# Hybrid mLSTM and pooling decoder layer: pooling groups placed inside the mLSTM phase, weight casts issued earlier, a broadcast matmul in bf16

## The chip, the cores and the metric

The kernel runs on the 8 cores of one Trainium2 chip. Each core takes one prompt sequence of 2048 tokens and 16 of the 128 one-token samples; nothing passes between cores. The time is that of the slowest core, in microseconds (us) on the device, for one execution.

On a core five engines each work through a queue of their own in order: PE (matrix multiply), ACT (activations and copies), DVE (vector work), POOL (simple vector work; it also issues the DMAs that convert a data type), and SP (issues all other DMAs). A wait for another engine's result stops the whole queue behind it.

## The reference, cut to what matters

One layer. Its mixing part has two halves fed by one projection: an mLSTM and a pooling mixer; then an output projection and an MLP.

```python
z = einsum('bld,de->ble', hn, w_in)              # q, k, v, o, gates, u
# mLSTM, per chunk:
w = exp(dmat - m[..., None])
s = einsum('bhtd,bhsd->bhts', q, k) * w
num = a[..., None] * (q @ C0) + s @ v
den = a * (q @ n0) + sum(s, -1)
h = num / maximum(abs(den), exp(-m))[..., None]
C1 = aL * C0 + einsum('bhs,bhsd,bhse->bhde', wL, k, v)
h = rmsnorm(h, g_head) * sigmoid(o)
# pooling mixer, 4 groups of 128 channels, windows 2, 4, 8, 16:
pooled = (trailing window sum of u) / win - u
p_out = einsum('blgc,gcd->blgd', pooled, w_pool) * pool_scale
mix = concatenate([h, p_out], -1) @ w_out
# then x += ga1 * rmsnorm(mix); MLP with squared ReLU, hidden 4096
```

The samples run one step of the same from a given state: `C_s = aL * C + wL * outer(k, v)` for 16 states of 4 x 128 x 128 on each core.

## The kernel before, in words

The program is one long list of operations written out in Python. `P.op(engine, ..., reads, writes)` appends to the engine's queue, and `_deps` adds the waits: an operation waits for the last writer of each name that it reads, and for the last writer and all readers of each name that it writes. The order of the calls is therefore the order in each queue.

*Setup.* Four parts of the modulation matrix `w_ada` are loaded and multiplied (`do_mod`, L308). The float32 weights are converted to bf16 copies in DRAM (`wb_in`, `wb_out`, `wb_up`, `wb_dn`) by DMAs that POOL issues (`cast`, L349): 4096 KB each for the first part of `w_in`, for each half of `w_up` and for each half of `w_down`, and 2048 KB for `w_out`. A cast waits for the load called `adaload3`. Later loads of weight blocks into three slots (`load_block`, L227, on SP) wait for their cast.

*Four tiles* of 512 tokens. For each: a norm, the input projection (L465, L476), the mLSTM phase, the pooling groups, the output projection (L476), a norm, the MLP. The next tile's norm and weight loads are started during the second MLP matmul.

*The mLSTM phase* treats the tile in four chunks j of 128 tokens with four helpers. `pre(j)`: q k on PE (L705), the weights `w` on DVE (L710), ACT (L713) and DVE (L714), the decays `abc` on ACT (L717), then on POOL `qaT` (L720) and `kw` (L727), the last of which waits for an exp on ACT that waits for L724 on DVE. `num(j)`: eight matmuls on PE (L737, L738) and a copy on ACT (L741). `upd(j)`: four matmuls on PE into `cup` (L747), four state updates on DVE that read `cup` (L751), a copy on ACT (L755). `post_a(j)`: a square on ACT, a reduction and some small operations on DVE (L761 to L777), ending in four products (L782, L787). `post_b(j)`: transposes on PE (L797) and a copy on ACT into `hT` (L800). They are called in this order:

```python
pre(0); pre(1)
num(0); upd(0); post_a(0)
pre(2)
num(1); upd(1); post_a(1); post_b(0)
pre(3)
num(2); upd(2); post_a(2); post_b(1)
num(3); upd(3); post_a(3); post_b(2); post_b(3)
```

*The pooling groups* come behind it. Group g doubles a window sum g + 1 times on POOL (L828 from `uext`, L833 after that; buffers `tmpA` and `tmpB` in turn), subtracts on DVE (L840, into `kT`), multiplies on PE (L850) and copies on ACT into `hT` (L852). The output projection reads all of `hT`. In the last tile a transpose (L858) and four small stores on SP stand between the groups and the load of `w_out`.

*The sample mixer* runs in the first tile after its pooling groups. For each of 16 samples b (loop from L1007 on): the state has been loaded to one of four buffers (L1011, L1036; 256 KB), PE multiplies the state by q (L1015), spreads `v` of row b over 128 partitions by a matmul with a one-hot column of `ident` (L1020, float32) and does the same for the decay (L1023); DVE makes the new state in four operations (L1025 to L1032); SP stores it (L1033) and then issues the load of sample b + 4 into the same buffer, which waits until that store has landed. Only then comes the next store in SP's queue.

## Time and profile before

| | |
|---|---|
| time, median of 2 runs | 1672.97 us (1668.56 to 1677.37) |
| the profiled execution's own time | 1667.45 us |
| its span, slowest core (core 4) | 1665.9 us; the 8 cores 1653.2 to 1665.9 us |
| busy: PE / DVE / ACT / POOL | 63% / 29% / 25% / 12% of the span |
| mean granted TensorE clock, core 4 | 0.777 of full speed |

The span goes from the first to the last instruction; the 1.55 us between it and the execution's own time lie around it. A busy share is an average over all stages. What a change in one stage is worth has to be read in that stage, from the order of events there. Times in the rows below count from the span's start.

### The profile page before, as it was taken

To read this page: it belongs to the slowest core of one execution; us is meant where nothing else is said; L and a number is where in the kernel's file an instruction comes from. 1 tells how busy PE (TensorE), PEld (TensorE's weight loads), DVE (VectorE), ACT (ScalarE), POOL (GpSimd) and SP (SyncE) were. 2 spreads that over 40 slices of the span, in tenths; PEclk is the share of its full clock that TensorE was granted. 3 is DMA by queue.
4 is the path that set the end of the run, shared out by engine and by line. 5 is a ranking of instruction groups with operands and counts; after the bars stand their busy time and mean duration, and the time that the engine had idled before them with its cause. 6 is when DMAs were issued, how large, how long until landed. Compare 5 with 4: busy or idle time off the path is not lost.

```text
span 1665.9 us, 17890 instructions; the slowest of 8 cores (1653.2 to 1665.9 us)
## 1 busy us (share of the span) xinstructions
PE 1048.4 (63%) x5708; PEld 595.1 (36%) x5708; DVE 487.6 (29%) x864; ACT 415.2 (25%) x931; POOL 194.1 (12%) x206
## 2 busy tenths in 40 slices
PE   2426831239477897988314999841499984134995
PEld 0003310226122342873212468321246832112475
DVE  2002434225432212015543210554321055404202
ACT  0003232000041232122324331332433133304312
POOL 3000213000000120000230210023021001300200
PEclk9667965555688787998657999965799997556998
DMA  8996299994437116523501553350145340071441
GB/s 144 155 144 126 21 133 109 124 136 127 135 124 255 52 52 203 154 77 103 177 0 51 152 142 114 125 177 1 51 148 137 122 127 26 1 158 51 126 128 51
DMA packets 163657, 184.83 MB, mean 111 GB/s; under 512 B 4332, under 2 KB 115980, under 8 KB 163040
## 3 DMA queue, kind: packets, MB, share of 16 engines
q1 hardware_dynamic: 138352, 159.43, 32.4%
q0 software_dynamic: 25216, 24.27, 14.5%
q8 instruction: 49, 0.80, 0.2%
q14 instruction: 40, 0.33, 0.1%
HBM read 194.91 MB, written 37.63 MB: 140 GB/s over the span
## 4 chain that ended last, share of the span: by engine, by line
PE 49%; DVE 16%; DMA 14%; ACT 10%; issue 7%; POOL 2%; DVEq 1%; SPq 1%; ACTq 0%; POOLq 0%
PE mm L476 22%; PE mm L465 19%; PE mm L308 3%; DMA tmpB<-g_pre 3%; DMA C_s<-ysb 2%; ACT abc L717 2%; ACT junk L488 1%; PE mm L1020 1%; ACT junk L485 1%; DVE Cst L751 1%; DMA slot<-wb_out 1%; DMA xt<-x_p 1%; PE stp L1015 1%; DMA ysb<-sC 1%; DMA abc<-b_ada 1%
## 5 line engine op out<-in xcount | busy, mean ns | idle before, releaser
L465 PE MATMUL mm<-hT,slot 128*128 128x512 bf16 (+1 forms) x1472 | 349.0, 401 | 29.1 <-ACT qT L590 20.2
L476 PE MATMUL mm<-slot,arena 128*128 128x256 bf16 x2048 | 227.8, 274 | 11.5 <-ACT junk L528 5.0
L465 PEld LDWEIGHTS mm<-hT,slot 128*128 128x128 bf16 (+1 forms) x1472 | 148.4, 102 | 223.5 <-issue 69.9
L476 PEld LDWEIGHTS mm<-slot,arena 128*128 128x128 bf16 x2048 | 201.1, 99 | 39.6 <-issue 15.3
L476 PE MATMUL mm<-slot,hT 128*128 128x512 bf16 x640 | 147.4, 393 | 28.0 <-DMA slot<-wb_out 25.6
L909 POOL TENSOR_TENSOR arena<-tmpB 128x512 bf16<-128x512 f32 x64 | 66.6, 1041 | 606.2 <-ACT tmpB L905 596.6
L308 PE MATMUL mm<-slot,siluT_t 128*17 128x512 f32 x192 | 103.3, 699 | 38.2 <-DMA slot<-w_ada 37.2
L491 DVE TENSOR_TENSOR ysb<-ysb,GA 128x1024 f32<-128x1024 f32 x32 | 39.2, 1225 | 266.7 <-ACT junk L488 266.7
L476 PEld LDWEIGHTS mm<-slot,hT 128*128 128x128 bf16 x640 | 64.0, 101 | 111.8 <-issue 41.9
L909 DVE TENSOR_TENSOR arena<-tmpA 128x512 bf16<-128x512 f32 x64 | 44.3, 692 | 190.4 <-ACT tmpA L905 190.4
L429 PE MATMUL mm<-ident,ysb 128*128 128x128 f32 x160 | 30.8, 371 | 80.0 <-DVE ysb L421 78.9
L925 ACT ACTIVATE ysb<-mm 128x256 f32<-128x256 f32 x64 | 24.5, 384 | 189.8 <-PE mm L476 189.8
L905 ACT ACTIVATE tmpA<-mm 128x512 f32<-128x512 f32 (+1 forms) x80 | 41.1, 514 | 90.0 <-PE mm L465 88.4
L905 ACT ACTIVATE tmpB<-mm 128x512 f32<-128x512 f32 (+1 forms) x80 | 41.2, 515 | 83.9 <-PE mm L465 77.8
L308 PEld LDWEIGHTS mm<-slot,siluT_t 128*17 128x17 f32 x192 | 20.2, 110 | 113.4 <-issue 113.0
L1015 PE MATMUL stp<-arena,ysb 128*128 128x1 f32 x128 | 29.7, 353 | 49.1 <-DMA ysb<-sC 49.1
L622 POOL TENSOR_TENSOR GO<-tmpA,ghbc 128x512 bf16<-128x512 f32 x8 | 10.2, 1269 | 427.6 <-DVE tmpA L621 427.6
L429 PEld LDWEIGHTS mm<-ident,ysb 128*128 128x128 f32 x160 | 28.3, 201 | 83.0 <-issue 83.0
L311 DVE TENSOR_TENSOR htok<-mm,abc 17x512 f32<-17x512 f32 x12 | 8.1, 678 | 138.9 <-PE mm L308 89.8
L1015 PEld LDWEIGHTS stp<-arena,ysb 128*128 128x128 f32 x128 | 28.5, 327 | 49.6 <-issue 49.4
L410 ACT ACTIVATE junk<-xt 128x512 bf16<-128x512 f32 x20 | 12.6, 629 | 116.2 <-DMA xt<-x_p 110.4
L850 PE MATMUL mm<-kT,wpool_b 128*128 128x512 bf16 x16 | 9.5, 595 | 48.0 <-DVE kT L840 35.0
(296 smaller groups left out, 1153.2 us busy)
## 6 DMA issues: line engine op xcount, KB each, us to landing
slot<-wb_up SPq DMA_DIRECT2D x16, 2048.0 KB, 12.5
slot<-wb_dn SPq DMA_DIRECT2D x16, 2048.0 KB, 11.1
slot<-w_ada SPq DMA_DIRECT2D x12, 2048.0 KB, 13.4
slot<-wb_in SPq DMA_DIRECT2D x8, 2048.0 KB, 9.5
xt<-x_p SPq DMA_DIRECT2D x16, 512.0 KB, 8.4
wb_up<-w_up POOLq DMA_DIRECT2D x2, 4096.0 KB, 73.8
wb_dn<-w_down POOLq DMA_DIRECT2D x2, 4096.0 KB, 89.2
slot<-wb_out SPq DMA_DIRECT2D x4, 2048.0 KB, 14.2
```

What stands on the lines that cost most here:

```text
L308: ins = e.matmul(bk[0:NM, :], lhsT=siluT[:, k, :], rhs=wv[:, k, :], start=(k == 0), stop=(k == 7))
L429: ins = e.transpose(out=bk[:, j * 128:(j + 1) * 128], in_=c.ysb(j)[:, k * 128:(k + 1) * 128], identity=ident[:, :])
L465: ins = e.matmul(bk[0:M, 0:c.nt], lhsT=wv[:, k, col0:col0 + M], rhs=rhs_hT[:, k, 0:c.nt], start=(k == 0), stop=(k == K - 1))
L476: ins = e.matmul(bk[0:Pn, 0:ncol], lhsT=lhs_hT[:, k, j * Pn:(j + 1) * Pn], rhs=wv[:, k, col0:col0 + ncol], start=(k == 0), stop=(k == K - 1))
L485: P.op("act", lambda e, j=j: e.activation(out=junk[0:Pn, :], in_=c.ysb(j)[:, 0:512], func=AF.Square, accum_out=c.sm[0:Pn, 8 + j:9 + j]), r ...
L488: P.op("act", lambda e, j=j: e.activation(out=junk[0:Pn, :], in_=c.ysb(j)[:, 512:1024], func=AF.Square, accum_out=c.sm[0:Pn, c.ssb + j:c.s ...
L491: P.op("dve", lambda e, j=j: e.tensor_tensor(out=c.ysb(j), in0=c.ysb(j), in1=c.GA[gi][0:Pn, :], op=ALU.mult), reads=[c.yname(j), c.ganame[ ...
L717: P.op("act", lambda e, h=h: e.activation(out=abc[:, h, :], in_=mubc[:, h, 1 + c0:1 + c0 + 128], func=AF.Exp, scale=-1.0, bias=mubc[:, h, ...
L905: P.op("act", lambda e, c=c, bk=bk, rt=rt: e.activation(out=rt[:, 0:c.nt], in_=bk[:, 0:c.nt], func=AF.Relu), reads=[bkn], writes=[rn])
L909: P.op(eng, lambda e, c=c, fb=fb, m=m, rt=rt: e.tensor_tensor(out=c.fT[:, fb * 8 + m, 0:c.nt], in0=rt[:, 0:c.nt], in1=rt[:, 0:c.nt], op=AL ...
L925: P.op("act", lambda e, c=c, j=j, cb=cb, bk=bk: e.activation(out=c.ysb(j)[:, cb * 256:(cb + 1) * 256], in_=bk[0:c.Pn, 0:256], func=AF.Copy ...
L1015: ins = e.matmul(stp[:, h * NS + b:h * NS + b + 1], lhsT=Cb[:, h, :], rhs=qTs[:, h, b:b + 1], start=True, stop=True)
```

## The change

Three edits.

1. The pooling group becomes a function `pool_group`. In tiles 1 to 3 its four calls (`pg(0)` to `pg(3)`) stand between the calls of the mLSTM phase; the window sums use part of the MLP's buffer `arena` (name `fT`), and the subtraction writes directly into `hT`. In tile 0 the groups stay behind the phase, as before.
2. The four casts of `w_up` and `w_down` are issued right behind that of `w_out`, in setup. Before, those of `w_up` stood ahead of tile 0's mLSTM phase and those of `w_down` behind it.
3. The matmul that spreads `v` takes a bf16 copy of the 16 x 16 identity (`identb`, made once on POOL) and a bf16 copy of `v` (`vb`, made once on ACT).

```diff
         cast("c_out", two(WB["w_out"]), two(W["w_out"]))
+        cast("c_up0", WB["w_up"][:, 0:2048], W["w_up"][:, 0:2048])
+        cast("c_up1", WB["w_up"][:, 2048:4096], W["w_up"][:, 2048:4096])
+        cast("c_dn0", two(WB["w_down"])[0:1024, :], two(W["w_down"])[0:1024, :])
+        cast("c_dn1", two(WB["w_down"])[1024:2048, :], two(W["w_down"])[1024:2048, :])
...
+        def pool_group(g, bufs, tgt, tname, first_tile):
+            win = 2 ** (g + 1)
...
+            while sh < win:
+                dstt, dn = bufs[bi]
+                if cur is None:
+                    P.op("pool", lambda e, sh=sh, dstt=dstt: e.tensor_tensor(
+                        out=dstt[:, sh:528], in0=uext[:, g, sh:528], in1=uext[:, g, 0:528 - sh], op=ALU.add),
+                        reads=["uext"], writes=[dn])
+                else:
+                    ct, cn = cur
+                    P.op("pool", lambda e, sh=sh, dstt=dstt, ct=ct: e.tensor_tensor(
+                        out=dstt[:, 2 * sh - 1:528], in0=ct[:, 2 * sh - 1:528], in1=ct[:, sh - 1:528 - sh], op=ALU.add),
+                        reads=[cn], writes=[dn])
...
+            P.op("dve", lambda e, ct=ct: e.scalar_tensor_tensor(
+                out=tgt(g), in0=ct[:, 16:528], scalar=1.0 / win, in1=uext[:, g, 16:528], op0=ALU.mult, op1=ALU.subtract),
+                reads=[cn, "uext"], writes=[tname])
...
+            bk, bkn = nextmm()
+            P.op("pe", lambda e, bk=bk: e.matmul(bk[:, :], lhsT=wpool_b[:, g, :], rhs=tgt(g), start=True, stop=True),
+                 reads=["wpool_b", tname], writes=[bkn])
+            P.op("act", lambda e, bk=bk: e.activation(out=hT[:, 4 + g, :], in_=bk[:, :], func=AF.Identity, scale=pscol[:, g:g + 1]),
+                 reads=[bkn, "pscol"], writes=["hT"])
...
-            if i == 0:
-                cast("c_up0", WB["w_up"][:, 0:2048], W["w_up"][:, 0:2048])
-                cast("c_up1", WB["w_up"][:, 2048:4096], W["w_up"][:, 2048:4096])
...
+            abufs = [(ar32[:, 0:528], "fT"), (ar32[:, 1024:1552], "fT")]
+            pg = (lambda g: pool_group(g, abufs, lambda g: hT[:, 4 + g, :], "hT", False)) if i >= 1 else (lambda g: None)
             pre(0)
             pre(1)
+            pg(0)
             num(0); upd(0); post_a(0)
             pre(2)
+            pg(1)
             num(1); upd(1); post_a(1); post_b(0)
             pre(3)
+            pg(2)
             num(2); upd(2); post_a(2); post_b(1)
+            pg(3)
             num(3); upd(3); post_a(3); post_b(2); post_b(3)
...
             if i == 0:
-                cast("c_dn0", two(WB["w_down"])[0:1024, :], two(W["w_down"])[0:1024, :])
-                cast("c_dn1", two(WB["w_down"])[1024:2048, :], two(W["w_down"])[1024:2048, :])
-            for g in range(4):
...
+                for g in range(4):
+                    pool_group(g, [(tmpA, "tmpA"), (tmpB, "tmpB")], lambda g: kT[:, g, :], "kT", True)
...
+    vb = arena[0:NS, 14848:15360]
+    P.op("act", lambda e: e.activation(out=vb, in_=zs[:, 1024:1536], func=AF.Copy), reads=["zs"], writes=["vb"])
...
+        selbb = identb[:, b:b + 1].to_broadcast([NS, 128])
         bkv, bkvn = nextmm()
-        P.op("pe", lambda e, selb=selb, bkv=bkv: e.matmul(bkv[:, :], lhsT=selb, rhs=v, start=True, stop=True),
-             reads=["ident", "zs"], writes=[bkvn])
+        P.op("pe", lambda e, selbb=selbb, bkv=bkv: e.matmul(bkv[:, :], lhsT=selbb, rhs=vb, start=True, stop=True),
+             reads=["identb", "vb"], writes=[bkvn])
```

What the order of the calls makes of the queues is shown at three places. A line number is that of the kernel named: the mLSTM phase stands 37 lines further down in the changed kernel, and the pooling group's L828, L833, L840, L850 and L852 are L583, L588, L595, L605 and L607 there.

DVE's queue in tile 1, from the end of `pre(2)` (L724) to the start of `post_a(1)` (L761), before:

```order
L722 COPY sm<-abc 128x4
L724 TENSOR_TENSOR sm<-ucol,mubc 128x4
L751 SCALAR_TENSOR_TENSOR Cst<-Cst,sm,cup 128x129 x4
L761 TENSOR_REDUCE sm<-tmpB 128x4
L762 TENSOR_SCALAR sm<-ysb 128x4
```

The same place after the change:

```order
L759 COPY sm<-abc 128x4
L761 TENSOR_TENSOR sm<-ucol,mubc 128x4
L595 SCALAR_TENSOR_TENSOR hT<-arena,uext 128x512
L788 SCALAR_TENSOR_TENSOR Cst<-Cst,sm,cup 128x129 x4
L798 TENSOR_REDUCE sm<-tmpB 128x4
L799 TENSOR_SCALAR sm<-ysb 128x4
```

The group's subtraction (L595) now stands ahead of the state update `Cst`; before, all four subtractions stood behind the last product of `post_a(3)`.

PE's queue at the same place, from the last matmul of `num(0)` to the first ones of `num(1)`, before:

```order
L738 MATMUL nump<-vtok,STb 128x129
L747 MATMUL cup<-vtok,kw 128x129 x4
L705 MATMUL stp<-qT,kT 128x128 x4
L737 MATMUL nump<-Cbf,ysb 128x129
L738 MATMUL nump<-vtok,ysb 128x129
```

After the change:

```order
L775 MATMUL nump<-vtok,STb 128x129
L784 MATMUL cup<-vtok,kw 128x129 x4
L742 MATMUL stp<-qT,kT 128x128 x4
L605 MATMUL mm<-hT,wpool_b 128x512
L774 MATMUL nump<-Cbf,ysb 128x129
L775 MATMUL nump<-vtok,ysb 128x129
```

The group's matmul (L605) stands ahead of the matmuls of `num(1)`, and these ahead of the `cup` matmuls of `upd(1)`.

POOL's queue in tile 1, from `pre(3)` (its `qaT` and `kw` go to the second buffers, in `ysb`) on, before:

```order
L720 TENSOR_TENSOR ysb<-qT,abc 128x512
L727 TENSOR_TENSOR ysb<-ktok,sm 128x512
L828 TENSOR_TENSOR tmpA<-uext 128x527 x2
L833 TENSOR_TENSOR tmpB<-tmpA 128x525
L828 TENSOR_TENSOR tmpA<-uext 128x527
```

After the change, from the end of `pre(2)` on:

```order
L764 TENSOR_TENSOR kw<-ktok,sm 128x512
L583 TENSOR_TENSOR arena<-uext 128x527
L588 TENSOR_TENSOR arena<-arena 128x525
L757 TENSOR_TENSOR ysb<-qT,abc 128x512
L764 TENSOR_TENSOR ysb<-ktok,sm 128x512
```

The adds of group 1 stand behind `kw` of `pre(2)` and ahead of POOL's part of `pre(3)`; before, all adds stood behind `pre(3)`.

## Rows read from the trace of the kernel before

**Rows 1.** Page, part 4: shares of the chain that ended last, by engine.

```profile
PE 49%; DVE 16%; DMA 14%; ACT 10%; issue 7%; POOL 2%; DVEq 1%; SPq 1%; ACTq 0%; POOLq 0%
```

**Rows 2.** Timeline, tile 1's pooling groups: start us, duration us, instruction [idle before it].

```profile
859.50 0.60 ACT L800 ACTIVATE hT<-mm 128x512 bf16<-128x512 f32 x1 [2.99 <-PE mm L797]
...
861.44 1.51 DVE L840 SCALAR_TENSOR_TENSOR kT<-tmpB,uext 128x512 bf16<-128x512 f32 x1 [2.72 <-POOL tmpB L833]
863.09 1.06 POOL L833 TENSOR_TENSOR tmpB<-tmpA 128x525 f32<-128x525 f32 x1 [0.69 <-DVE kT L840]
...
864.29 1.05 POOL L833 TENSOR_TENSOR tmpA<-tmpB 128x521 f32<-128x521 f32 x1
865.59 0.69 DVE L840 SCALAR_TENSOR_TENSOR kT<-tmpA,uext 128x512 bf16<-128x512 f32 x1 [2.64 <-POOL tmpA L833]
...
866.64 0.59 PE L850 MATMUL mm<-kT,wpool_b 128*128 128x512 bf16 x1 [2.71 <-DVE kT L840]
...
874.27 15.41 PE L476 MATMUL mm<-slot,hT 128*128 128x512 bf16 x64 [1.09 <-ACT hT L852]
```

**Rows 3.** Timeline, tile 1's mLSTM phase: the events around upd(0) to upd(3).

```profile
817.19 1.71 DVE L751 SCALAR_TENSOR_TENSOR Cst<-Cst,sm,cup 128x129 f32<-128x129 f32 x4
...
818.24 1.04 POOL L727 TENSOR_TENSOR ysb<-ktok,sm 128x512 bf16<-128x512 bf16 x1
...
819.88 0.27 PE L737 MATMUL nump<-Cbf,ysb 128*128 128x129 bf16 x1 [3.25 <-ACT Cbf L755]
...
820.70 0.64 PE L747 MATMUL cup<-vtok,ysb 128*128 128x129 bf16 x4
...
829.57 1.71 DVE L751 SCALAR_TENSOR_TENSOR Cst<-Cst,sm,cup 128x129 f32<-128x129 f32 x4
...
830.64 1.04 POOL L727 TENSOR_TENSOR kw<-ktok,sm 128x512 bf16<-128x512 bf16 x1
...
842.02 1.71 DVE L751 SCALAR_TENSOR_TENSOR Cst<-Cst,sm,cup 128x129 f32<-128x129 f32 x4
...
843.09 1.04 POOL L727 TENSOR_TENSOR ysb<-ktok,sm 128x512 bf16<-128x512 bf16 x1
...
849.88 1.70 DVE L751 SCALAR_TENSOR_TENSOR Cst<-Cst,sm,cup 128x129 f32<-128x129 f32 x4
```

**Rows 4.** Timeline of PE and of SP's queue, end of tile 3's mixer.

```profile
1459.89 1.06 PE L858 MATMUL mm<-ident,uext 128*15 128x128 f32 x4
...
1463.81 0.37 SPq L227 DMA_DIRECT2D slot<-wb_out  x1
```

**Rows 5.** Windows (engine busy time and count, PEclk, DMA share, GB/s); issues and landings of casts.

```profile
160.00:180.00 20.00, 20.00 (x93) 8.69 (x92) 4.99 (x6) 4.27 (x8) 0.00 (x0) 1.00 0.01 2
...
L349 POOL DMA_DIRECT2D wb_up<-w_up x2: 2519/2545/2571, 194.2 to 196.7; - x2
...
L349 POOL DMA_DIRECT2D wb_dn<-w_down x2: 1568/1595/1622, 258.9 to 260.5; - x2
...
DMA to landing us min/median/max: 71.7/89.2/106.8
```

**Rows 6.** Chain of waits in order of time, sample loop: start us, length us, what.

```profile
323.29 18.89 DMA C_s<-ysb
342.70 20.90 DMA C_s<-ysb
```

**Rows 7.** Timeline of the sample loop late in its course: SP's queue and PE.

```profile
396.28 1.87 PE L1015 MATMUL stp<-arena,ysb 128*128 128x1 f32 x8
...
398.07 2.07 PE L1020 MATMUL mm<-arena,ident 16*128 16x512 f32 x2
...
400.06 0.37 SPq L1036 DMA_DIRECT2D ysb<-sC  x1
400.29 1.87 PE L1015 MATMUL stp<-arena,ysb 128*128 128x1 f32 x8
...
403.86 0.37 SPq L1036 DMA_DIRECT2D ysb<-sC  x1
```

More of the change, by code:

```diff
@@ L192, in build_nc @@
         htok = sb("htok", [128, 512])
-        ident = sb("ident", [128, 128]); mbig = sb("mbig", [128, 128]); ghbc = sb("ghbc", [128, 128])
+        identb = sb("identb", [NS, NS], BF16); ident = sb("ident", [128, 128]); mbig = sb("mbig", [128, 128]); ghbc = sb("ghbc", [128, 128])
         wpool_b = sb("wpool_b", [128, 4, 128], BF16); pscol = sb("pscol", [128, 4])
@@ L234, in build_nc @@
              reads=["ident"], writes=["ident"])
+        P.op("pool", lambda e: e.tensor_copy(out=identb[:, :], in_=ident[0:NS, 0:NS]), reads=["ident"], writes=["identb"])
         P.op("pool", lambda e: e.memset(mbig[:, :], 0.0), writes=["mbig"])
@@ L558, in early_prenorm_b @@
                         reads=[bkn, "modT0", "modT1"], writes=["hT"])
-        SAMPLE_ARENA = ["zs", "hist0", "hist1", "hist2", "hist3", "qTs", "wkTs", "qCs", "abcs", "n0s", "call", "sil"]
+        SAMPLE_ARENA = ["vb", "zs", "hist0", "hist1", "hist2", "hist3", "qTs", "wkTs", "qCs", "abcs", "n0s", "call", "sil"]
         zs = ar32[0:NS, 0:2568]
@@ L568, in build_nc @@
         n0s = ar32[0:NS, 7680:7680 + 512]
+        def pool_group(g, bufs, tgt, tname, first_tile):
+            win = 2 ** (g + 1)
+            cur = None
+            sh = 1
+            bi = 0
+            while sh < win:
[9 more added lines that the diff above has]
+                        reads=[cn], writes=[dn])
+                cur = bufs[bi]
+                bi ^= 1
+                sh *= 2
+            ct, cn = cur
+            P.op("dve", lambda e, ct=ct: e.scalar_tensor_tensor(
+                out=tgt(g), in0=ct[:, 16:528], scalar=1.0 / win, in1=uext[:, g, 16:528], op0=ALU.mult, op1=ALU.subtract),
+                reads=[cn, "uext"], writes=[tname])
+            if first_tile:
+                ot, on = bufs[bi]
+                P.op("dve", lambda e, ct=ct, ot=ot: e.tensor_tensor(out=ot[:, 0:16], in0=ct[:, 16:32], in1=invcnt[:, g, :], op=ALU.mult),
+                     reads=[cn, "invcnt"], writes=[on])
+                P.op("dve", lambda e, ot=ot: e.tensor_tensor(out=tgt(g)[:, 0:16], in0=ot[:, 0:16], in1=uext[:, g, 16:32], op=ALU.subtract),
+                     reads=[on, "uext"], writes=[tname])
+            bk, bkn = nextmm()
[3 more added lines that the diff above has]
+                 reads=[bkn, "pscol"], writes=["hT"])
         pref = None
@@ L942, in sample_mixer @@
     onec, stp = g("onec"), g("stp")
+    identb, arena = g("identb"), g("arena")
+    vb = arena[0:NS, 14848:15360]
+    P.op("act", lambda e: e.activation(out=vb, in_=zs[:, 1024:1536], func=AF.Copy), reads=["zs"], writes=["vb"])
     hT_s, pooledT_s, wpool_b, pscol = g("hT_s"), g("pooledT_s"), g("wpool_b"), g("pscol")
```

35 lines of the change are left out of this document (removed).

## The prediction

> **What bounds the kernel now.** I read the chain of waits first: PE holds 49% of it, but DVE, DMA and ACT hold 16%, 14% and 10% [rows 1], so there are stages with other limits, and the change touches two of them. The timeline then shows what each is. From the first `pre` of a tile to its output projection, DVE and ACT hand work to each other and PE only serves them; behind that comes the pooling tail, POOL, DVE, PE, ACT in turn [rows 2, 3]. In the sample loop of tile 0 the first stores take 18.89 and 20.90 us [rows 6], while POOL's casts are still in flight; later a sample takes 4.01 us [rows 7].
>
> **Edit 1, what it removes.** In tile 1 the last copy of `post_b(3)` ends at 860.10, and the output projection starts at 874.27, because it also waits for the four groups [rows 2]. With the groups gone it could start about 0.25 us after that copy, so 13.9 us earlier. Tile 2 has the same pattern. In tile 3 the projection waits for a load of `w_out` that SP issues at 1463.81 behind stores, which wait for the transposes at 1459.89 [rows 4]; these stand behind the groups too, and move up by about the same. Three tiles: 41.7 us.
>
> **Edit 1, what it adds.** The queues run in order, and that decides here. `pg(1)` stands between `pre(2)` and `num(1)`. Its adds can't start before `kw` of `pre(2)` has left POOL. Its subtraction on DVE waits for the adds, and the state update L751 of `upd(1)` stands behind it. Its matmul on PE waits for the subtraction, and behind it stand `num(1)` and the `cup` matmuls, which L751 needs as well. Before, those matmuls were done long before DVE came to L751; now they lie in its chain. From the end of the last add to the start of L751:
> - add to subtraction 0.25 (864.29 + 1.05 to 865.59), subtraction 0.69, to PE 0.36, the matmul 0.59 [rows 2];
> - `num` and `cup` from 819.88 to 821.34, 1.46 [rows 3]; back to DVE 0.2, an estimate from the 0.25 above.
>
> Sum 3.55 us. An add takes 1.06, and one that follows another starts 1.20 after it (863.09 to 864.29) [rows 2]. So, with the ends of `kw` and the starts of L751 of before [rows 3]:
> - `pg(0)`, one add: 819.28 + 1.06 + 3.55 = 823.89; L751 was at 817.19: 6.7 us late.
> - `pg(1)`, two: 831.68 + 2.26 + 3.55 = 837.49 for 829.57: 7.9 us.
> - `pg(2)`, three: 844.13 + 3.46 + 3.55 = 851.14 for 842.02: 9.1 us.
> - `pg(3)` stands behind `post_a(2)`. Its four adds (4.7 us) start after the subtraction of `pg(2)` and end while DVE is still in `post_a(2)`; no wait for POOL. But the subtraction, the matmul, `num(3)` and `cup` stand ahead of L751 at 849.88: 0.69 + 0.36 + 0.59 + 1.46 + 0.2 + a gap of 0.1 = 3.4 us.
>
> Nothing takes these up: after L751 come the copy to `Cbf`, the square, the reduction and the products, each waiting for the one before. 27.1 us a tile, 81.3 in three. The copies to `hT` on ACT (0.6 to 0.7 each) fall into its waits, where `Cst` is late, and cost nothing; without that cover 12 of them would cost 8 us. Net of edit 1: 81.3 - 41.7 = **+39.6 us**. Bounds: if DVE and PE had half of the waits covered by something I don't see, 0; if the adds of `pg(3)`, which run beside `upd(2)`, also held DVE for their 4.7 us, 39.6 + 14 = 54. I see an L840 of 1.51 us for 0.69 beside an add [rows 2], but no such thing in L751, which took 1.71 with POOL's `kw` beside it and 1.70 without [rows 3], so I take none.
>
> **Edit 2, the casts.** They run one after the other in POOL's DMA queue. Before, the queue was empty from about 160 (the DMA share of 160 to 180 is 0.01) until POOL issued the `w_up` casts at 194.2; the last `w_down` cast, issued at 260.5, landed 106.8 later, at 367.3 [rows 5]. After, the queue goes on at 160 without the gap of 34 us. Up to 160 it was never empty, so loads and casts compete as before, and the end moves to about 333. POOL's own time for the four issues, some 8 us [rows 5], falls into its idle stretch ahead of the first `GO` product; it costs nothing, and at most these 8 us if it didn't.
>
> What that is worth is read in the sample loop. Its first loads, from 299, still meet the casts. The first store was issued at 323.29 and took 18.89, the next 20.90 [rows 6]; SP's queue holds all later loads behind them. With the casts over at 333, I take the first store to land 3.4 us later, at 336.5 (later turns from one load's issue through a store to the next load take 3.80, 400.06 to 403.86 [rows 7]: 3.4 for the store and 0.37 to issue the load). Loads of samples 4 to 15 follow in turns of 3.80: the last at 336.5 + 11 x 3.80 = 378.3, where it was at 403.86: 25.6 us. Bounds: casts that end 6 us later leave 20; casts that are over before the loop starts give about 50.
>
> **Edit 3.** The float32 matmul takes 2.07 us in its two passes [rows 7]; the nearest bf16 one of 512 columns is L850 with 0.59 [rows 2]. 16 x 1.48 = 24 us of PE. But SP's turn of 3.80 us stands beside PE's 4.01 [rows 7], so nearly all of that ends in a wait for loads. What remains is the tail: sample 15's matmuls started at 400.29 + 2 x 4.01 = 408.3, 4.4 us after its load was issued, and would start 1.1 earlier and end another 1.4 earlier: 2.5 us. The copy `vb` is one ACT operation of about 0.6, made while ACT is idle; `identb` is tiny. I put both at 0, at most 1.
>
> **Sum**, against the profiled execution's own time: 1667.45 + 39.6 - 25.6 - 2.5 = **1679 us**. The median of the two runs lies 5.5 higher, so a fresh median may lie up to that above the sum. Two effects of 28 and 40 us, each some 2% and of opposite sign, leave no change that a measurement of this kernel can tell from none (2%, 33 us).
>
> **The rivals.**
> - *The groups really hide.* If something lets DVE and PE pass the group's steps (adds that are early, an order that I misread), edit 1 gives its 41.7: 1667.45 - 41.7 - 28.1 = 1598 us. For it speaks that POOL is idle for some 10 us in each chunk; against it, that `kw` comes late in that chunk and the adds stand behind it [rows 3]. The Trainium skill, Perfetto Trace Analysis, section Optimization Strategy, says that stages with different limits may gain from being interleaved; by that rule this rival would be the forecast. The rows speak against it, since here both stages run through DVE and PE in a chain. Chance 0.11.
> - *The casts end before the loop.* Then its stores never take 19 us: 1667.45 + 39.6 - 52 = 1655 us. It needs four casts of 4096 KB in 139 us from 160; from 194.2 to 367.3 they took 173 us [rows 5], with the loop's transfers beside them. Chance 0.10.
> - *The casts don't end earlier, slower than before.* If the hoisted casts run slower beside tile 0's own loads and stores by as much as the gap gives, the stores of the loop stay at 19 to 21 us, edit 2 is worth nothing, and only the tail of 2.5 is left: 1667.45 + 39.6 - 2.5 = 1705 us. It decides if the last cast lands after about 363. For it: casts, loads and stores use the same DMA engines; against: the stretch from 160 to about 180 held no other traffic [rows 5]. Chance 0.11.
>
> **Chances and range.** Forecast 0.68, rivals 0.11, 0.10, 0.11. The range takes in the second rival's 1655, the first one's half way (edit 1 at 15 instead of 39.6) and nearly all of the way to the third, with some us for the scatter of the two runs: 1648 to 1704. Faster by over 2% needs under 1640: the first rival and a little of a half-hidden edit 1, 0.13. Slower by over 2% needs over 1706: half of the third rival and part of the upper bound of edit 1, 0.12. Within 2%: 0.75.
>
> **What will show it.** In tiles 1 to 3 the group's subtraction should wait for POOL three times and L751 start about 2.5 us behind it; the stretch from a tile's first L710 to its output projection should grow by some 13 us. The last cast should land near 333, the first store of the loop take about 14, the others 3 to 4, and the turn stay at 3.8, with PE waiting for loads. If `num` and `cup` aren't late, or a cast lands after 350, I am wrong in edit 1 or edit 2.

## The result and the profile after

The changed kernel takes 1712.21 us (median of 11 runs, 1704.28 to 1753.79), the kernel before on the same chip 1678.22 us (10 runs). The ratio is **1.0205, 95% interval 1.0173 to 1.0238**: slower by about 2%, some 34 us, where 1679 us had been forecast against the profiled execution's 1667.45 us, 11.5 more. The profiled execution took 1700.22 us, 32.8 more than that of before; its slowest core is core 7, its span 1698.7 us.

First the page of the kernel after, its shares of the chain that ended last by engine. It answers to [rows 1].

```profile
PE 43%; DVE 15%; issue 14%; ACT 9%; DMA 8%; another core or an unknown queue 5%; POOL 4%; DVEq 1%; SPq 1%; ACTq 0%; POOLq 0%
```

DMA fell from 14% to 8%, but most of that isn't edit 2's doing. The chain now runs back through POOL's casts into setup, where one wait of 92.58 us, up to the cast of `w_out`, is put to "another core or an unknown queue"; these are the 5%. Before, the chain's longest DMA pieces in its first 129 us summed to 96 us. What counts is that "issue" doubled from 7% to 14%. "issue" is time in which an engine stands still and no semaphore event says why. The timeline of the kernel after shows where, with POOL and PE in tile 0; columns are start us, duration us, instruction, and in brackets the idle time before it with its releaser.

```profile
109.31 1.05 POOL L350 DMA_DIRECT2D wb_out<-w_out  x1 [93.12 <-DMA slot<-w_ada]
110.36 5.04 POOL L350 DMA_DIRECT2D wb_up<-w_up  x2
131.28 1.57 POOL L350 DMA_DIRECT2D wb_dn<-w_down  x1 [15.88 <-issue]
218.77 1.57 POOL L350 DMA_DIRECT2D wb_dn<-w_down  x1 [85.92 <-issue]
220.35 1.27 POOL L662 TENSOR_TENSOR GO<-tmpA,ghbc 128x512 bf16<-128x512 f32 x1
...
222.46 1.87 PE L481 MATMUL mm<-slot,hT_s 128*16 128x512 bf16 x4 [39.72 <-ACT tmpA L657]
...
277.47 1.16 POOL L757 TENSOR_TENSOR qaT<-qT,abc 128x512 bf16<-128x512 bf16 x1 [45.48 <-ACT abc L754]
```

POOL in the kernel before, the first `GO` product and the first `qaT`:

```profile
181.77 1.27 POOL L622 TENSOR_TENSOR GO<-tmpA,ghbc 128x512 bf16<-128x512 f32 x1 [67.50 <-DVE tmpA L621]
...
225.49 1.16 POOL L720 TENSOR_TENSOR qaT<-qT,abc 128x512 bf16<-128x512 bf16 x1 [26.24 <-ACT abc L717]
```

POOL issues four casts in 24 us and then stops for 85.92 us in front of the fifth. No semaphore is named. Behind it in POOL's queue stands the first `GO` product, which ran at 181.77 before and runs at 220.35 now. ACT can't refill `tmpA` until it has run, and PE, which needs ACT to empty its banks, stands idle for 39.72 us. The landings tell what POOL waited for (DMAs of two tensors, us from issue to landing; the second fence is the list of issues of the stretch 200 to 230 us).

```profile
L350 POOL DMA_DIRECT2D wb_up<-w_up x2: 2524/2528/2532, 110.4 to 112.9; - x2
...
DMA to landing us min/median/max: 108.1/119.3/130.6
```

```profile
wb_dn<-w_down POOLq DMA_DIRECT2D x1, 4096.0 KB, 112.9
```

The first half of `w_up`, issued at 110.4, landed 108.1 later, at 218.5; POOL went on at 218.77. On all eight cores POOL went on 0.3 to 0.4 us after this landing. The stop of 15.88 us ahead of the third large cast is of the same kind: a cast of `w_in`, issued in setup at 13.33, landed 117.6 later, at 130.9, and POOL went on at 131.28. The last cast, issued at 218.77, landed 112.9 later, at 331.7; 333 had been forecast.

So the casts are over before the sample loop, but the loop begins late. SP's queue at the loop's first loads, before:

```profile
299.38 10.52 SPq L1011 DMA_DIRECT2D ysb<-sC  x4
```

SP's queue and PE in the loop, kernel after:

```profile
351.64 2.04 SPq L1021 DMA_DIRECT2D ysb<-sC  x4
...
360.56 0.39 SPq L1044 DMA_DIRECT2D C_s<-ysb  x1
363.10 0.37 SPq L1047 DMA_DIRECT2D ysb<-sC  x1
...
406.08 0.37 SPq L1047 DMA_DIRECT2D ysb<-sC  x1
...
399.26 0.60 PE L1031 MATMUL mm<-arena,identb 16*128 16x512 bf16 x1
...
401.23 1.84 PE L1025 MATMUL stp<-arena,ysb 128*128 128x1 f32 x8 [1.14 <-DMA ysb<-sC]
```

The first loads of the loop went out at 351.64 (299.38 before, 52 later), as late as `qaT` of the first chunk (277.47 for 225.49 us). No store takes 19 us any more [rows 6]: eleven turns from 363.10 to 406.08, 3.91 each. The last load stands at 406.08, before at 403.86 [rows 7]: the loop got shorter by what it started later. The bf16 matmul takes 0.60 in place of 2.07, and PE then waits about 1 us a sample for its load.

Up to tile 1's first chunk little is won or lost: on the two slowest cores it starts at 805.24 and before at 805.73 (medians of the eight cores 794.8 and 800.5). The kernel before:

```profile
805.73 1.72 DVE L710 SCALAR_TENSOR_TENSOR tmpA<-mubc,ucol,mbig 128x128 f32<-128x128 f32 x4 [5.96 <-DMA mubc<-muscr]
```

The loss comes behind it. Timeline of tile 1 in the kernel after, at its first chunk, around `pg(0)` and at the end; it answers to [rows 2, 3].

```profile
805.24 1.72 DVE L747 SCALAR_TENSOR_TENSOR tmpA<-mubc,ucol,mbig 128x128 f32<-128x128 f32 x4 [5.75 <-DMA mubc<-muscr]
...
818.97 1.06 POOL L583 TENSOR_TENSOR arena<-uext 128x527 f32<-128x527 f32 x1
820.14 0.69 DVE L595 SCALAR_TENSOR_TENSOR hT<-arena,uext 128x512 bf16<-128x512 f32 x1 [3.15 <-POOL arena L583]
821.08 0.59 PE L605 MATMUL mm<-hT,wpool_b 128*128 128x512 bf16 x1 [10.95 <-DVE hT L595]
...
822.33 0.64 PE L784 MATMUL cup<-vtok,kw 128*128 128x129 bf16 x4
...
823.08 1.71 DVE L788 SCALAR_TENSOR_TENSOR Cst<-Cst,sm,cup 128x129 f32<-128x129 f32 x4 [2.25 <-PE cup L784]
...
843.19 1.71 DVE L788 SCALAR_TENSOR_TENSOR Cst<-Cst,sm,cup 128x129 f32<-128x129 f32 x4 [2.24 <-PE cup L784]
...
864.05 1.71 DVE L788 SCALAR_TENSOR_TENSOR Cst<-Cst,sm,cup 128x129 f32<-128x129 f32 x4 [2.14 <-PE cup L784]
...
874.95 1.71 DVE L788 SCALAR_TENSOR_TENSOR Cst<-Cst,sm,cup 128x129 f32<-128x129 f32 x4 [2.35 <-PE cup L784]
...
885.34 1.01 PE L481 MATMUL mm<-slot,hT 128*128 128x512 bf16 x2 [1.00 <-ACT hT L837]
```

Read it downwards from 818.97 to 823.08: add, subtraction, matmul, `num`, `cup`, state update, each released by the one above, with 10.95 us of idle PE ahead. The tail is gone: 10.4 us from the last one to the output projection, where it was 24.4. The table gives the mixer of each tile from its first weights operation on DVE to the output projection, in us:

| | tile 1 | tile 2 | tile 3 | sum against before |
|---|---|---|---|---|
| before | 68.5 | 67.4 | 95.3 | |
| after | 80.1 | 79.5 | 103.1 | +31.4 |

These 31.4 are nearly all of the 32.8 us.

### The profile page after: what moved, and what is told of

Same layout as the page of the kernel before. It is cut to its first block, busy times and chain, and to the rows that moved or that the text cites. A ratio compares the mean times of both kernels' runs of the same rounds, so it can differ in the third digit from the quotient of the medians.

```text
span 1698.7 us, 17797 instructions; the slowest of 8 cores (1658.7 to 1698.7 us)
## 1 busy us (share of the span) xinstructions
PE 1020.0 (60%) x5692; PEld 590.3 (35%) x5692; DVE 487.1 (29%) x864; ACT 416.5 (25%) x932; POOL 193.7 (11%) x207
## 3 DMA queue, kind: packets, MB, share of 16 engines
q0 software_dynamic: 25216, 24.27, 14.6%
## 4 chain that ended last, share of the span: by engine, by line
PE 43%; DVE 15%; issue 14%; ACT 9%; DMA 8%; another core or an unknown queue 5%; POOL 4%; DVEq 1%; SPq 1%; ACTq 0%; POOLq 0%
PE mm L481 20%; PE mm L470 18%; PE mm L309 2%; DMA C_s<-ysb 2%; DMA tmpB<-g_pre 2%; ACT abc L754 2%; ACT junk L493 1%; ACT junk L490 1%; DVE Cst L788 1%; DVE tmpA L747 1%; DMA mubc<-muscr 1%; DMA slot<-wb_out 1%; DVE tmpB L661 1%; DMA slot<-wb_dn 1%
## 5 line engine op out<-in xcount | busy, mean ns | idle before, releaser
L481 PE MATMUL mm<-slot,arena 128*128 128x256 bf16 x2048 | 227.8, 274 | 17.6 <-DMA slot<-wb_dn 9.7
L470 PEld LDWEIGHTS mm<-hT,slot 128*128 128x128 bf16 (+1 forms) x1472 | 148.2, 102 | 228.5 <-issue 74.3
L481 PE MATMUL mm<-slot,hT 128*128 128x512 bf16 x640 | 149.1, 397 | 24.4 <-DMA slot<-wb_out 22.2
L309 PE MATMUL mm<-slot,siluT_t 128*17 128x512 f32 x192 | 98.9, 675 | 36.4 <-DMA slot<-w_ada 35.5
L605 PE MATMUL mm<-hT,wpool_b 128*128 128x512 bf16 x12 | 7.0, 584 | 163.5 <-DVE hT L595 163.5
L434 PE MATMUL mm<-ident,ysb 128*128 128x128 f32 x160 | 30.9, 373 | 78.8 <-DVE ysb L426 77.8
L605 PEld LDWEIGHTS mm<-hT,wpool_b 128*128 128x128 bf16 x12 | 1.3, 104 | 166.5 <-issue 166.5
```

The lines of the kernel that those rows point to most:

```text
L309: ins = e.matmul(bk[0:NM, :], lhsT=siluT[:, k, :], rhs=wv[:, k, :], start=(k == 0), stop=(k == 7))
L434: ins = e.transpose(out=bk[:, j * 128:(j + 1) * 128], in_=c.ysb(j)[:, k * 128:(k + 1) * 128], identity=ident[:, :])
L470: ins = e.matmul(bk[0:M, 0:c.nt], lhsT=wv[:, k, col0:col0 + M], rhs=rhs_hT[:, k, 0:c.nt], start=(k == 0), stop=(k == K - 1))
L481: ins = e.matmul(bk[0:Pn, 0:ncol], lhsT=lhs_hT[:, k, j * Pn:(j + 1) * Pn], rhs=wv[:, k, col0:col0 + ncol], start=(k == 0), stop=(k == K - 1))
```

## The experiments

Each kernel was timed beside the kernel before on its own chip. The kernel before differs between chips by up to 16 us (1672.97 to 1688.7), so ratios count, and stretches are compared inside a stage, on the slowest core of each trace. A "mixer" is the stretch of the table above. "The groups" are edit 1, "the casts" edit 2.

**1. The groups alone.** The changed kernel with edits 2 and 3 undone:

```diff
-        cast("c_up0", ...); cast("c_up1", ...); cast("c_dn0", ...); cast("c_dn1", ...)   # setup
+            if i == 0: cast("c_up0", ...); cast("c_up1", ...)    # stage 4, as before
+            if i == 0: cast("c_dn0", ...); cast("c_dn1", ...)    # stage 5, as before
-            bkv: lhsT=selbb, rhs=vb
+            bkv: lhsT=selb, rhs=v
```

> Edit 1 alone: the pooling groups inside the mLSTM phase of tiles 1 to 3; the casts and the broadcast matmul as before. Theory A (all of the loss is edit 1, by the in-order queues of DVE and PE; the casts and the bf16 matmul come out at nothing): the time before plus 12 us a tile, about 36 us, 1.021 of before. Theory B (POOL's stop in tile 0 also costs in the end, and edit 1 only part): plus 10 to 20 us. What the prediction had for edit 1: plus 39.6 us.

Measured: 1719.19 us, ratio 1.0194 (1.0161 to 1.0228); the mixers of tiles 1 to 3 take 80.8, 79.0 and 106.6, together 35.2 us more. The groups alone lose as much as the whole change, as Theory A has it.

**2. The casts alone.**

```diff
         cast("c_out", two(WB["w_out"]), two(W["w_out"]))
+        cast("c_up0", ...); cast("c_up1", ...); cast("c_dn0", ...); cast("c_dn1", ...)     # setup
-            if i == 0: cast("c_up0", ...); cast("c_up1", ...)    # stage 4
-            if i == 0: cast("c_dn0", ...); cast("c_dn1", ...)    # stage 5
```

> Edit 2 alone: all four casts issued behind that of w_out, nothing else changed. Theory A (POOL is stopped in the issue of the last cast until an earlier one has landed; the tile's gates wait for POOL; what the sample loop gains is what tile 0 lost): the same time as before within 6 us, the loop 50 us later and 50 us shorter. What the prediction had: 25.6 us faster, 0.985. Theory B (the stop costs): 10 to 20 us slower.

Measured: 1697.95 us, ratio 1.0069 (1.004 to 1.0098). The timeline of POOL shows the stop again, without the groups:

```profile
144.27 1.57 POOL L349 DMA_DIRECT2D wb_dn<-w_down  x1 [23.01 <-issue]
240.67 1.57 POOL L349 DMA_DIRECT2D wb_dn<-w_down  x1 [94.83 <-issue]
242.25 1.27 POOL L626 TENSOR_TENSOR GO<-tmpA,ghbc 128x512 bf16<-128x512 f32 x1
```

The first half of `w_up` landed at 240.3 here, 0.4 ahead of POOL's issue. Edit 2 as it stands gains nothing; alone it loses about 12 us, as Theory B has it. Together with the groups it costs less than that (1.0205 for 1.0194). A trace of each shows where a difference lies: on the eight cores the stop ended between 224.5 and 250.1 us here, and between 202.9 and 230.3 in the changed kernel. Why the casts landed later here stays open.

**3. The last cast later.** Three casts early, the second half of `w_down` behind the `GO` products of tile 0:

```diff
+        cast("c_up0", ...); cast("c_up1", ...); cast("c_dn0", ...)     # setup
             stage(4 + 10 * i)
-            if i == 0: cast("c_up0", ...); cast("c_up1", ...)
+            if i == 0: cast("c_dn1", ...)
...
             stage(5 + 10 * i)
-            if i == 0: cast("c_dn0", ...); cast("c_dn1", ...)
```

> Three casts early, the fourth (second half of w_down) behind the GO products of tile 0, where the w_up casts stood; nothing else changed. Theory A (only the fourth cast stops POOL, and behind the GO products a stop of POOL up to the first mLSTM chunk costs nothing): tile 0's mLSTM phase starts where it did before, the last cast lands near 333 instead of 367, 20 to 30 us faster than before, 0.982 to 0.988. If any early cast slows tile 0's own loads, less than 10 us faster.

Measured: 1661.24 us, ratio 0.9843 (0.9812 to 0.9874), -26.5 us, as Theory A has it. POOL's timeline:

```profile
186.64 1.27 POOL L625 TENSOR_TENSOR GO<-tmpA,ghbc 128x512 bf16<-128x512 f32 x1 [46.06 <-DVE tmpA L624]
...
240.16 1.61 POOL L349 DMA_DIRECT2D wb_dn<-w_down  x1 [40.70 <-issue]
241.78 1.17 POOL L722 TENSOR_TENSOR qaT<-qT,abc 128x512 bf16<-128x512 bf16 x1
```

`GO` is in time again. The stop has moved with the cast: POOL is held at the last cast until 240.16, 0.4 us after the first half of `w_up` landed (239.8), and only `qaT` stands behind it.

**4. Larger pieces.** The casts as in the change, but each of the four in pieces four times as long, so a quarter as many:

```diff
-            e.dma_start(out=dst, in_=src, max_dma_last_dim=2048)
+            e.dma_start(out=dst, in_=src, max_dma_last_dim=2048 if name == "c_out" else 8192)
```

> All four casts early as in edit 2, but each written as rows of 2048 elements instead of 512, a quarter of the descriptors; nothing else changed. If POOL is stopped for want of room for descriptors, it isn't stopped here: the fourth issue follows the third within 3 us, the GO products come near 182, and the time falls by 20 to 30 us, 0.982 to 0.988 (more, up to 50, if larger pieces also make the casts faster). If POOL is stopped by the number of casts or of bytes in flight, it stops near 131 again until about 218 and the time is that of before within 6 us.

Measured: 1677.19 us, ratio 0.992 (0.9886 to 0.9954): faster than before, but short of the 0.982 to 0.988 expected. Timeline of POOL and PE:

```profile
122.40 1.50 POOL L349 DMA_DIRECT2D wb_dn<-w_down  x2
...
213.98 1.27 POOL L626 TENSOR_TENSOR GO<-tmpA,ghbc 128x512 bf16<-128x512 f32 x1 [90.09 <-DVE tmpA L625]
...
203.62 15.77 PE L480 MATMUL mm<-slot,hT 128*128 128x512 bf16 x62 [15.33 <-DMA slot<-wb_in]
...
247.40 5.90 PE L469 MATMUL mm<-hT,slot 128*4 128x512 bf16 x16 [24.46 <-DMA slot<-wb_in]
```

All four casts are issued in 3 us (1.51 for those of `w_up` ahead of the 1.50 shown), with as many bytes in flight and no stop. POOL's DMA queue moves the same 24.27 MB in 12,928 packets, where it took 25,216. So POOL's queue holds only so many pieces in flight; that the limit goes by pieces and not by bytes or by the number of DMAs is shown. Where exactly it lies was not tried. But on three cores, the slowest among them, `GO` is late again (205.7 to 214.0 us; 181.5 to 185.9 on the other five), for another reason. Tile 0's own weight loads now land after 37.1, 78.7 and 96.9 us (median of the first two 38.0, and 48.7 for the third, with the casts as early in short pieces, run 2), and PE waits for them 15.33 and 24.46. Why larger pieces press harder on SP's loads no run here shows. The Trainium skill, DMA: Bandwidth & Descriptors, section Queues, rings and completion order, says that each DMA engine takes turns between the queues that have work for it, a packet at a time. That would fit; no run here tests it.

**5. The group's matmul behind the state update.** The groups alone, but with matmul and copy taken out of the chain (`pgm(j)`); adds and subtraction stay.

```diff
-            num(0); upd(0); post_a(0)
+            num(0); upd(0); pgm(0); post_a(0)      # and so for 1, 2, 3
```

> The groups alone, as in the run with the groups alone, but each group's PE matmul and ACT copy stand behind the state update of their chunk; the POOL adds and the DVE subtraction stay where the change put them. Theory A (what costs is the chain add, subtraction, matmul, num, cup that the order of two queues makes): the PE part leaves the chain, the DVE part stays. The state updates are late by 4.2, 5.4, 6.6 and 0.8 us, 17.0 a tile, the tail of 13.9 us stays saved: about +3 us a tile, +9 us in all, ratio 1.002 to 1.009, where the groups alone gave 1.019. Rival B (it is the load itself, engines that slow each other while the adds run, not the place in PE's queue): the ratio stays at 1.015 to 1.02.

Measured: 1708.18 us, ratio 1.015 (1.0098 to 1.0202). The mixers of tiles 1 to 3 take 74.3, 72.5 and 97.3 us, 12.9 more than before, where the groups alone took 35.2 more. Timeline, tile 1:

```profile
836.63 0.69 DVE L598 SCALAR_TENSOR_TENSOR hT<-arena,uext 128x512 bf16<-128x512 f32 x1 [3.16 <-POOL arena L586]
837.24 1.70 DVE L791 SCALAR_TENSOR_TENSOR Cst<-Cst,sm,cup 128x129 f32<-128x129 f32 x4
...
839.58 0.67 ACT L575 ACTIVATE hT<-mm,pscol 128x512 bf16<-128x512 f32 x1
...
840.14 0.62 ACT L800 ACTIVATE tmpB<-ysb 128x512 f32<-128x512 f32 x1
```

The update now follows the subtraction at once; by the stretches, two thirds of the net cost went with PE's order alone. They are 4 us above Theory A's 9, and the copy L575, which stands ahead of the square L800 on ACT, may be a reason. But the ratio speaks for Rival B: its interval takes in 1.015 to 1.02, and Theory A's 1.009 lies just outside. So the next kernel takes the copy away too.

**6. Matmul and copy behind.** As 5, with the copy behind the square of `post_a(j)`:

```diff
-            num(0); upd(0); pgm(0); post_a(0)
+            num(0); upd(0); cp = pgm(0); post_a(0, after_square=cp)      # and so for 1, 2, 3
```

> As the run with the matmul behind the state update, and the group's copy on ACT moved too, from ahead of the square to behind it; adds and subtraction stay where the change put them. Theory A: DVE's wait for the add and the subtraction is all that is left in the chain, 17.0 us a tile less the tail of 13.9: the mixers of tiles 1 to 3 grow by 3 to 4 us each (+6 and +5 in tiles 1 and 2 with the copy ahead), ratio 1.004 to 1.009. Rival B (load, not place): the ratio stays at 1.012 to 1.018, as with the copy ahead, and the mixers don't shrink.

Measured: 1694.69 us, ratio 1.0066 (1.004 to 1.0093), which is Theory A's. The mixers take 73.5, 71.9 and 97.0 us, 11.1 more than before, and 1.0066 of 1686 us is also 11 more. They shrank by only 1.8 us against run 5, so the copy was a small part; by the ratios the time fell by 14. Most of run 5's surplus thus lay outside the mixers, and what it was stays open; run 5's interval is wide and nearly touches this one's. In tiles 1 and 2 the mixers grew by 4.9 and 4.5 us and not by 3 to 4: Theory A is a little too low.

**7. The groups cut up by queue.** Adds early, into ten buffers of their own; subtraction and matmul behind `upd(j)`; the copy behind the square of `post_a(j)`.

```diff
+            adds(0)
             pre(0); pre(1)
-            pg(0)
-            num(0); upd(0); post_a(0)
+            adds(1); adds(2)
+            num(0); upd(0); b = submm(0); post_a(0, after_square=copy(b))
             pre(2)
-            pg(1)
-            num(1); upd(1); post_a(1); post_b(0)
+            adds(3)
+            num(1); upd(1); b = submm(1); post_a(1, after_square=copy(b)); post_b(0)
...
```

> The groups alone, cut up by queue: the adds on POOL into buffers of their own, ahead of the chunk in which they are used (group 0 ahead of pre(0), groups 1 and 2 behind pre(1), group 3 behind pre(2)); the subtraction on DVE and the matmul on PE behind the state update of chunk j; the copy on ACT behind the square of post_a(j). The same operations on the same engines in the same phase. Theory A: DVE, PE and ACT each have an idle stretch of over 0.7 us at that place (1.35 us, several us, 2.3 us), no state update is late, and the tail of 13.9 us is saved three times: -30 to -41 us, ratio 0.975 to 0.983. Rival B (the groups cost their time in this phase wherever they stand, by load on shared resources): at least half of the cost of the groups alone stays, ratio 0.99 to 1.01.

Measured: 1653.82 us, ratio 0.9862 (0.9805 to 0.9919), -23 us. The mixers take 58.4, 59.4 and 82.6 us, 30.9 less than before. Rival B falls by the mixers, though the interval just reaches its 0.99: the same operations in the same phase gain when no queue waits for them. The early adds, their separate buffers and the later subtraction came in one step; what each is worth by itself was not tried. But the three tails alone are worth 41, and the ratio falls short of Theory A's 0.975 to 0.983. Timeline of DVE and POOL, tile 1:

```profile
832.57 1.51 POOL L854 TENSOR_TENSOR arena<-uext 128x527 f32<-128x527 f32 x1
...
833.58 0.69 DVE L802 TENSOR_REDUCE sm<-tmpB 128x4 f32<-128x512 f32 x1 [0.42 <-ACT tmpB L800]
...
834.22 1.06 POOL L859 TENSOR_TENSOR arena<-arena 128x525 f32<-128x525 f32 x1
834.45 0.85 DVE L805 TENSOR_TENSOR sm<-sm,ysb 128x4 f32<-128x4 f32 x1
...
835.24 1.06 POOL L854 TENSOR_TENSOR arena<-uext 128x527 f32<-128x527 f32 x1
835.40 0.92 DVE L807 TENSOR_TENSOR sm<-sm,ucol 128x4 f32<-128x4 f32 x1
```

Operations of four columns, 0.16 us before, take 0.85 and 0.92, and each ends when the POOL add beside it ends (835.30 for 835.28, 836.32 for 836.30). With a third one of 0.82 that is 2.1 us, by which the chunk is longer (14.48 from update to update for 12.38). The reduction L802, which reads one operand, starts in the middle of an add and takes 0.69, as before. The next run tells whether that is the cause.

**8. All adds in one chunk.** As 7, with `adds(3)` moved up to `adds(1); adds(2)`:

```diff
-            adds(1); adds(2)
+            adds(1); adds(2); adds(3)
...
-            adds(3)
```

> As the split groups, but group 3's four adds too stand behind pre(1), so that all nine adds of groups 1 to 3 run on POOL during chunk 0 and none in chunk 1. In the split groups each of these two chunks was 2.1 to 2.5 us longer than before (state update to state update 14.48 and 14.94 for 12.39 and 12.48 us in tile 2), and in it three 128x4 operations of DVE took 0.82 to 0.92 us for 0.16 and ended when a POOL add ended. Theory P (DVE's operation waits for the running POOL add): chunk 1 goes back to 12.4 to 12.6 us, chunk 0 stays at 14.4 to 17; in all from -7 us to +5 us against the split groups. Rival Q (the inserted subtraction, matmul and copy cost the 2 us): chunk 1 stays at 14.4 to 15, since these stay in it.

Measured: 1662.5 us, ratio 0.9867 (0.9827 to 0.9907). Timeline of DVE, tile 1:

```profile
840.08 1.10 DVE L828 SCALAR_TENSOR_TENSOR htok<-ysb,sm,GO 128x128 f32<-128x128 f32 x1
...
848.22 1.71 DVE L791 SCALAR_TENSOR_TENSOR Cst<-Cst,sm,cup 128x129 f32<-128x129 f32 x4
...
860.67 1.71 DVE L791 SCALAR_TENSOR_TENSOR Cst<-Cst,sm,cup 128x129 f32<-128x129 f32 x4
```

Chunk 1, with the inserted subtraction, matmul and copy but no adds, takes 12.45 us again. Chunk 0, with nine adds, takes 17.6 (830.61 to 848.22): the four products, 0.35 before, take 1.0 to 1.3 there. Theory P holds, and Q falls; chunk 0 is a little longer than P's 14.4 to 17. The bill is about the same, paid in one chunk: the three mixers take 204.0 us for run 7's 200.3.

**9. The last cast behind the mLSTM phase.** As 3, but at stage 5, where it stood in the kernel before.

```diff
+        cast("c_up0", ...); cast("c_up1", ...); cast("c_dn0", ...)     # setup
-            if i == 0: cast("c_up0", ...); cast("c_up1", ...)    # stage 4
...
             stage(5 + 10 * i)
-            if i == 0: cast("c_dn0", ...); cast("c_dn1", ...)
+            if i == 0: cast("c_dn1", ...)
```

> Three of the four casts early, the last one behind tile 0's mLSTM phase, where it stood in the kernel before. No groups, no bf16. Theory C (POOL stops at the cast that is issued while too many before it are unfinished, and its queue with it; issued behind the phase, some 260 us, the one cast before it that has to end has ended): neither the GO products near 182 to 187 us nor qaT near 225 us wait, and the sample loop has fewer casts beside it: -30 to -38 us, ratio 0.977 to 0.982, better than the 0.984 with the last cast issued ahead of the phase. Rival D (the hoisted casts slow tile 0 by their traffic, and what POOL does is a by-product): no better than 0.984.

Measured: 1665.69 us, ratio 0.9846 (0.9812 to 0.9879), -26 us: as Rival D has it, no better than run 3. But not for its reason, as the timeline of POOL and SP's queue shows:

```profile
255.41 1.61 POOL L349 DMA_DIRECT2D wb_dn<-w_down  x1
...
327.52 0.38 SPq L1032 DMA_DIRECT2D C_s<-ysb  x1
335.18 0.37 SPq L1035 DMA_DIRECT2D ysb<-sC  x1
...
377.67 0.37 SPq L1035 DMA_DIRECT2D ysb<-sC  x1
```

POOL isn't stopped at the last cast, as Theory C has it, and the loop starts early. But it can't end earlier: its first store takes until about 335, while the last cast, which lands at 337.4, is still in flight, and from there eleven turns of 3.9 us lead to the last load at 377.67. On the eight cores the last load stands 40 to 49 us behind the landing of the last cast, and in run 3 39 to 47. It stood between 377.7 and 396.8 in run 3, here between 373.3 and 389.4; before, between 398.4 and 412.3. So the end of the casts sets the end of the loop, and an earlier start alone gains nothing. The -26 us are what the prediction gave for edit 2.

**10. The bf16 matmul alone.**

```diff
-            bkv: lhsT=selb, rhs=v
+            bkv: lhsT=selbb, rhs=vb
```

> The bf16 spreading matmul alone on the kernel before. Theory (SP's turn of store and load sets the pace of the sample loop, so PE's 1.5 us a sample end in a wait): -1 to -4 us, ratio 0.9975 to 0.9995. Rival (PE's 4.01 us a sample sets the pace): 16 x 1.5 = -24 us, ratio 0.986.

Measured: 1689.66 us, ratio 1.0011 (0.9972 to 1.0051). The -24 us of the rival are excluded; -1 to -4 can't be told from nothing.

**11. The changed kernel with one line moved.** All of the change, but the last cast at stage 5:

```diff
-        cast("c_dn1", ...)                          # setup
+            if i == 0: cast("c_dn1", ...)           # stage 5
```

> The changed kernel with one line moved: the last cast is issued behind tile 0's mLSTM phase, where it stood before; the groups stay as the change has them. If the stop of POOL is the one step that the prediction had wrong, this is the kernel that the prediction described: ratio 1.007 by its sum (1679 to 1667), 1.004 by the runs of the parts (1.019 x 0.985). If something else in the change cost the time, it stays at 1.015 to 1.02.

Measured: 1693.71 us, ratio 1.0035 (1.0015 to 1.0055). That is 1673 us by the profiled execution of before: within 6 us of the 1679 that the prediction had given for the change. Against the groups alone (run 1, 1.0194) the ratio is 27 us lower; the sum gave edits 2 and 3 together 28.1.

**12. All three edits, mended.** Runs 7 and 9 together, with the bf16 matmul.

> All three edits, mended: the groups cut up by queue (as in the split groups), three casts early and the last behind tile 0's mLSTM phase, the bf16 matmul. If the two causes are separate, as the theory has it (one lies in tiles 1 to 3, one in tile 0), the ratios of the two runs multiply: 0.986 x 0.985 = 0.971, range 0.962 to 0.978. If the gains share something (time won in one place is lost again at the next transfer), the ratio stays above 0.98.

Measured: 1627.87 us, ratio **0.9651 (0.9616 to 0.9686)**, 59 us faster than the kernel before. The page of this kernel:

```profile
span 1622.2 us, 17776 instructions; the slowest of 8 cores (1590.6 to 1622.2 us)
```

So the two gains add up, as they should if the causes are separate; the gain is even a little above the product of the parts, 0.971.

## Why the prediction was wrong

**The step that failed** is in the part on edit 2: "POOL's own time for the four issues, some 8 us [rows 5], falls into its idle stretch ahead of the first `GO` product; it costs nothing, and at most these 8 us if it didn't." The time of four issues was right: it is the sum of 5.04 and twice 1.57. But an issue isn't only its own time. POOL can't issue a cast while too many pieces of earlier ones are in flight, and everything behind it in its queue waits as well: 85.92 us here, 94.83 with the casts alone, no stop with a quarter of the pieces (run 4). So the -25.6 us for edit 2 didn't come. Run 11 shows that this was the step: with only that one cast moved, the time is close to the sum. I had the upper bound from the issues' durations; the right bound would have been the landing of an earlier cast, 72 to 107 us after its issue [rows 5]. In the kernel before the stop didn't show: when the fourth was issued, at 260.5, the first half of `w_up` had landed (250.9), and three large ones were in flight. In none of the traces of kernels with pieces of the old length were there four.

**Edit 2, the other steps, were right.** The last cast landed at 331.7 (333 forecast), the turns are 3.91 (3.80 taken), no store takes 19 us. The 14 us forecast for the first store couldn't show: when it was issued, at 360.56, the casts were over. The term of -25.6 us came out as -26.5 and -26 where POOL isn't held ahead of `GO` (runs 3 and 9), and as some +12 where POOL is held (run 2). In the change it came out near 0: in the trace the loop's last load stands at 406.08, where it had stood at 403.86.

**Edit 1 was right in its mechanism and some 5 to 8 us too dear.** State updates of tile 1 late by 6.4, 7.7, 8.4 and 3.0 us were measured for 6.7, 7.9, 9.1 and 3.4; the tail saved 14.0 for 13.9. Three tiles cost 31.4 us in the change and 35.2 alone, for 39.6 in the sum. The most mis-sized one is tile 3, +7.7 in the change for 13.2: from the last state update to the projection it got shorter by 17 us, not 13.9, because the load of `w_out`, issued at 1502.62, took 19.0 us to the projection's start there and 22.8 before. That part scatters: tile 3's mixer lies between 91.0 and 98.8 us on the eight cores before, and between 99.9 and 109.8 after. Run 11's mixers cost 39.4 us, but 8 of these are one store, of `C_p`, that took 8.36 us to issue for 0.39.

Run 6 shows what the orders of the queues are worth. With the matmul and the copy moved, the mixers' net cost of 35.2 us falls to 11.1. But the state updates of tile 1 are still late by 18.7 us in all, of 25.6 in the change. So DVE's wait for the adds and its subtraction makes most of the lateness, and it alone is more than the tail of 14 gives back.

**One bound was dismissed on too little.** I took nothing for adds that hold DVE, because L751 was as long with POOL beside it as without. But L751 reads one of its two tensors, `cup`, from PSUM, the buffers that PE's matmuls write. In runs 7 and 8 operations of DVE that read two operands from SBUF, where the other buffers named here lie, do wait for the running add, 2 to 5 us a chunk. In the change itself the zero was right: the update at 864.05 takes 1.71 beside the adds of `pg(3)`, and elsewhere DVE waits for the adds anyway. The Trainium skill, SBUF — State Buffer, section Who interferes with whom, has the rule: "A DVE instruction with two SBUF inputs contends with a GpSimd instruction that reads SBUF". GpSimd is POOL. The traces agree: 0.85 and 0.92 for 0.16 with two such inputs, and 0.69 as before for the reduction L802 with one.

**Edit 3** isn't contradicted: the bf16 matmul takes 0.60 (0.59 taken) and PE waits for loads. The -2.5 us themselves are not shown, since alone it makes no difference that can be measured.

**The rivals.** None of the three came. The nearest in its time was "the casts don't end earlier", 1705 us; but its mechanism, casts that land after 363, is refuted by the landing at 331.7. "The groups really hide" didn't happen in the change, and in run 7 it does in part. The Trainium skill, Perfetto Trace Analysis, section Optimization Strategy, says that interleaving stages with different limits may improve performance. Here it cost 33 us with one order of the queues (run 1) and gained 23 with another (run 7).

## What to carry to other kernels

- Moving a DMA earlier in the queue of an engine that also computes raises two questions: how long its issue takes, and whether the queue can take it at all. If earlier transfers are still in flight, bound the issue by their landing, and name what stands behind it. Move casts ahead only as far as the first that would have to wait.
- Work interleaved into a chain of waits has to be cut by queue. The producer goes early, into buffers of its own; the consumer goes on each engine behind the operation that the chain needs next. A group kept together as one call puts all its waits into the chain: +35 us and -31 us in the mixers came from the same operations.
- A loop whose end is set by something outside gains nothing from an earlier start. Ask first what its end waits for.

## What the runs showed that I had not expected

- POOL stopped at a cast until the oldest large one had landed, each time 0.3 to 0.4 us after it: 85.92, 94.83 and 40.70 us on the slowest cores of three kernels. With pieces four times as long it didn't stop.
- Those larger pieces slowed SP's loads beside them: the three loads of `w_in` landed after 37.1, 78.7 and 96.9 us, and PE waited for them.
- A POOL add of 1.06 us makes a DVE operation of 0.16 us last 0.82 to 0.92 when that reads two operands from SBUF and starts while the add runs.
